# Seven half-size products in place of eight for four more projections of a hybrid decoder step

### What is the reference?

```python
def mixer_layer(h, pos, s5_h0, ssd_s0, conv_buf, ret_s0, p):
    xn = rmsnorm(h, p['norm1_w'])
    proj = xn @ p['w_in']          # 1024 x 9232
    u, z, xbc, dt, q, k, v, g, gates = jnp.split(proj, split_at, axis=-1)
    ...                            # S5 mixer -> y_a
    y_b = gated_group_rmsnorm(y_ssd, z, p['ssd_norm_w']) @ p['w_ssd_out']
    ...                            # retention -> y_c
    gate = jax.nn.sigmoid(gates.reshape(bsz, L, 3, D_MODEL))
    merged = gate[:, :, 0] * y_a + gate[:, :, 1] * y_b + gate[:, :, 2] * y_c
    h = h + merged @ p['w_out']
    hn = rmsnorm(h, p['norm2_w'])
    h = h + jnp.square(jax.nn.relu(hn @ p['w_mlp_up'])) @ p['w_mlp_down']

def gated_group_rmsnorm(y, z, w):  # 4 groups of 256 channels
    yf = y * jax.nn.silu(z)
    yg = yf.reshape(yf.shape[:-1] + (4, 256))
    yg = yg * lax.rsqrt(jnp.mean(yg * yg, axis=-1, keepdims=True) + EPS)
    return yg.reshape(yf.shape) * w
```

### Which lines change?

The units z, gate1, ssdo and wo are done in chunks of 256 output columns by the same seven products as the MLP, in both layers. One function, `fast_chunk`, now does all of them. The token sums of xn are formed by GpSimd early in the layer and serve z and gate1; those of SSD's normalised output and of the merged sum are formed by VectorE in halves. The weight sums of gate1 and ssdo (S1 to S4) are all formed by GpSimd; those of z, wo and the MLP stay split between VectorE and GpSimd. The folds of all four are on VectorE. The reciprocal roots of the SSD norm are spread over the partitions by four TensorE matmuls into PSUM in place of four GpSimd broadcasts. The merge of gate2 moves from the gate2 and gate1 units into ssdo. Some tables leave the constants: the scale of the rotated keys goes into the drain, the causal mask is narrower, and the expansion matrix is replaced by a broadcast of the identity. The diff, cut to its core:

```diff
+FAST = [{"z", "gate1", "ssdo", "wo"}, {"z", "gate1", "ssdo", "wo"}]
+SUMS_ON_DVE = {"z", "wo", "mlp"}
+NOT_DRAINED = {"ssdo"}
...
+                def fast_chunk(key, rhs, ts, opens=True, closes=True, alone=True, before=None):
+
+                    lyr, name, c = key
+                    n, c = CHUNK[key], c % RING
+                    place = sums[:, n % 2, :, :, :]
+                    t1, t2, t4, t3 = ts
+                    operands = {M1: (quad(c, 0, 0), token_quad(rhs, 0, 0)), M2: (quad(c, 0, 1), token_quad(rhs, 1, 0)),
+                                M6: (place[:, 1, :, :], t2), M5: (place[:, 0, :, :], t1),
+                                M7: (quad(c, 1, 0), t3), M4: (quad(c, 1, 1), t4),
+                                M3: (place[:, 2, :, :], token_quad(rhs, 1, 1))}
+                    chunk_landed(pe, key)
+                    for i, (left, right) in operands.items():
+                        if opens and i in OPENS_BANK:
+                            use_ended(pe, BANK_BEFORE[key][PRODUCT_PLACE[i][0]])
+                        if i == M6:
+                            pe.wait_ge(s2_ready, n + 1)
+                        elif i == M7:
+                            pe.wait_ge(s3_ready, n + 1)
+                        elif i == M3:
+                            pe.wait_ge(s4_ready, n + 1)
+                        for k in range(4):
+                            if before:
+                                before(i, k)
+                            mm = pe.matmul(product(i), left[:, k, :], right[:, k, :],
+                                           start=opens and k == 0 and (alone or i in OPENS_BANK),
+                                           stop=closes and k == 3 and (alone or i in CLOSES_BANK))
+                        if i == M3:
+                            mm.then_inc(chunk_done, 1)
+                        elif closes and i in (M1, M6, M7):
+                            mm.then_inc(products, 1)
+
+                def tokens(t):
+                    return [t[:, i, :, :] for i in range(4)]
 
                 def prep(lyr):
                     s = of_layer[lyr]
@@ -622,7 +676,7 @@
...
-                    def in_z(b):
-                        if b == 2:
-                            s5_toeplitz(1)
-                        elif b == 5:
-                            s5_outputs(1)
-                    unit("z", xn, before=in_z)
+                    def in_z(c):
+                        def before(i, k):
+                            if k > 0:
+                                return
+                            if c == 0 and i == M6:
+                                layer_wait(pe, lyr, "t_xn_ready", 1)
+                            elif c == 0 and i == M5:
+                                s5_toeplitz(1)
+                            elif c == 2 and i == M5:
+                                s5_outputs(1)
+                        return before
+
+                    for c in range(RING):
+                        fast_chunk((lyr, "z", c), xn, tokens(t_x), before=in_z(c))
...
-                        mm = pe.matmul(o[:, 96 + 17 * b:96 + 17 * b + 17], expand[0:HEADS, b, :], dts[:, DT_RHS, 0:17],
-                                       start=True, stop=True)
+                        for h2 in range(2):
+                            hd = 2 * b + h2
+                            mm = pe.matmul(o[64 * h2:64 * h2 + 64, 96 + 17 * b:96 + 17 * b + 17],
+                                           ident[0:HEADS, hd:hd + 1].to_broadcast([HEADS, HEAD_DIM]), dts[:, DT_RHS, 0:17],
+                                           start=True, stop=True)
...
-                    unit("gate1", xn, before=lambda b: group_means("sn") if b == 5 else None)
-                    unit("ssdo", xc[:, :, 0:TOK], ready="ssd_norm")
-                    unit("wo", m_, ready="merged")
+
+                    def root_rows():
+
+                        layer_wait(pe, lyr, "roots", 2)
+                        for hh in range(4):
+                            o = open_fill(f"sr{hh}")
+                            close_fill(pe.matmul(o[:, 0:TOK], ident[:, 32 * hh:32 * hh + 1].to_broadcast([P, P]), roots,
+                                                 start=True, stop=True), f"sr{hh}")
+
+                    def in_gate1(c):
+                        def before(i, k):
+                            if c == 1 and i == M7 and k == 0:
+                                group_means("sn")
+                            elif c == 2 and i == M7 and k == 0:
+                                root_rows()
+                        return before
+
+                    for c in range(RING):
+                        fast_chunk((lyr, "gate1", c), xn, tokens(t_x), before=in_gate1(c))
+
+                    def first_ssdo(i, k):
+                        if i == M1:
+                            drained(pe, f"sr{k}")
+                        elif i == M6 and k % 2 == 0:
+                            layer_wait(pe, lyr, "t_xc_ready", k // 2 + 1)
+
+                    for c in range(RING):
+                        fast_chunk((lyr, "ssdo", c), xc[:, 0:NB, 0:TOK], tokens(t_xc), before=first_ssdo if c == 0 else None)
+
+                    def first_wo(i, k):
+                        if i == M1:
+                            layer_wait(pe, lyr, "merged", k + 1)
+                        elif i == M6 and k % 2 == 0:
+                            layer_wait(pe, lyr, "t_m_ready", k // 2 + 1)
+
+                    for c in range(RING):
+                        fast_chunk((lyr, "wo", c), m_, tokens(t_m), before=first_wo if c == 0 else None)
...
-                    def z_block(b, ps):
-                        copy(zg[:, b, :], ps, 0.5)
-                        return tanh(m_[:, b, :], ps)
-
-                    def in_z(b):
-                        if b == 0:
-                            act.wait_ge(s["newst_ready"], 1)
-                            filled(act, "K1")
-                        elif b == 2:
-                            keep_toeplitz(1)
-                        elif b == 5:
-                            keep_outputs(1)
-                            load_state(0)
-                    drain_unit(lyr, "z", z_block, before=in_z)
+                    def z_tanh(c):
+                        act.wait_ge(combined, 3 * GROUP[lyr, "z", c] + 3)
+                        tanh(pair_at(O_M, c), pair_at(O_ZG, c)).then_inc(act_drained, 1)
+
+                    act.wait_ge(s["newst_ready"], 1)
+                    filled(act, "K1")
+                    keep_toeplitz(1)
+                    z_tanh(0)
+                    z_tanh(1)
+                    keep_outputs(1)
+                    load_state(0)
+                    z_tanh(2)
+                    z_tanh(3)
...
+                    def gate1_first(c):
+                        keep_first(GROUP[lyr, "gate1", c], O_QK + PAIR * c)
+
+                    def gate1_tanh(c):
+                        act.wait_ge(combined, 3 * GROUP[lyr, "gate1", c] + 3)
+                        tanh(pair_at(O_QK, c), pair_at(O_QK, c)).then_inc(act_drained, 1)
+
+                    gate1_first(0)
+                    for k in range(NB):
+                        act.wait_ge(s["ssd_yz"], PER_LAYER["ssd_yz"] * lyr + k + 1)
+                        nc.scalar.activation(sq8[:, k, :], xc[:, k, 0:TOK], ACT.Square).then_inc(s["ssdsq"], 1)
+                    gate1_first(1)
+                    gate1_tanh(0)
+                    root_mean(lyr, roots, "sn", 2 * P)
+                    gate1_first(2)
+                    gate1_tanh(1)
+                    gate1_first(3)
+                    gate1_tanh(2)
+                    gate1_tanh(3)
+                    for c in range(RING):
+                        keep_first(GROUP[lyr, "ssdo", c], O_U + PAIR * c)
+                    layer_wait(act, lyr, "merged", 4)
+                    for c in range(RING):
+                        keep_first(GROUP[lyr, "wo", c], O_U + PAIR * c)
...
+                def weight_sums(key):
+
+                    n, c, place = CHUNK[key], key[2] % RING, sums[:, CHUNK[key] % 2, :, :, :]
+                    chunk_landed(dve, key)
                     if n >= 2:
-                        layer_wait(dve, lyr, "chunk_done", n - 1)
-                    else:
-                        dve.wait_ge(proj_filled, block_at(lyr, "ssdo") + 8)
-                    place = sums[:, n % 2, :, :, :]
-                    V.tensor_tensor(place[:, 0, :, :], quad(n % RING, 1, 0), quad(n % RING, 1, 1), ALU.add)\
-                        .then_inc(s["s12_ready"], 1)
-                    layer_wait(dve, lyr, "s12_ready", 2 * n + 1)
-                    V.tensor_tensor(place[:, 1, :, :], place[:, 0, :, :], quad(n % RING, 0, 0), ALU.subtract)\
-                        .then_inc(s["s12_ready"], 1)
+                        dve.wait_ge(chunk_done, n - 1)
+                    if n >= 1:
...
+                def parts(at):
+
```

(221 more changed lines are left out.)

301 lines of the change are left out of this document (108 added, 193 removed).

### What does the profiler show before the change?

One profiled execution on the slowest core, in us unless ns is written; L12 is line 12 of the kernel. 1 busy time (PEld: TensorE's weight loads), 2 busy tenths in 40 slices (PEclk: granted clock), 3 DMA queues, 4 the chain that ended last, 5 costly groups with the idle time before them and its releaser, 6 DMA issues.

```text
span 1514.3 us, 23934 instructions
## 1 busy us (share of the span) xinstructions
PE 1483.1 (98%) x9302; PEld 1320.1 (87%) x9302; DVE 924.7 (61%) x2519; ACT 457.8 (30%) x1176; POOL 423.6 (28%) x456
## 2 busy tenths in 40 slices
PE   9999999999999999899999999999999999999997
PEld 7888888888778899799998888888887888999997
DVE  3968984595675246688536549618847742564434
ACT  2114444642343122210011352444524421222001
POOL 0002820021220026365420047000213200376642
PEclk9999999999999999899999999999999999999999
DMA  9533423496476459344464434234954844555541
GB/s 269 159 112 112 142 84 112 114 288 209 131 217 208 143 170 209 112 140 165 150 214 142 131 118 142 89 106 136 321 166 133 257 158 158 157 168 167 167 168 57
DMA packets 294453, 242.28 MB, mean 160 GB/s; under 512 B 31966, under 2 KB 292942, under 8 KB 293982
## 3 DMA queue, kind: packets, MB, share of 16 engines
q1 hardware_dynamic: 209392, 200.46, 42.0%
q10 hardware_dynamic: 84948, 40.29, 9.9%
HBM read 219.87 MB, written 21.12 MB: 159 GB/s over the span
## 4 chain that ended last, share of the span: by engine, by line
PE 80%; DVE 14%; ACT 2%; ACTq 1%; issue 1%; DMA 1%; POOL 0%; DVEq 0%
PE psum L629 46%; PE psum L957 24%; PE psum L653 2%; ACT arena L998 2%; PE psum L708 1%; PE psum L710 1%; DVE arena L1767 1%; PE psum L597 1%; PE psum L707 1%; DVE arena L1849 1%; PE psum L873 1%; DVE arena L1718 1%; DVE arena L1650 1%; DVE arena L1639 1%; PE psum L691 1%
## 5 line engine op out<-in xcount | busy, mean ns | idle before, releaser
L629 PE MATMUL psum<-arena 128*128 128x264 f32 x3840 | 872.9, 387 | 2.0 <-ACT arena L998 2.0
L629 PEld LDWEIGHTS psum<-arena 128*128 128x128 f32 x3840 | 725.9, 190 | 134.8 <-ACT arena L998 3.3
L957 PE MATMUL psum<-arena 128*128 128x132 f32 x3584 | 409.1, 276 | 0.2 <-ACT arena L998 0.2
L957 PEld LDWEIGHTS psum<-arena 128*128 128x128 f32 x3584 | 408.0, 190 | 0.5 <-issue 0.3
L998 ACT ACTIVATE arena<-psum 128x264 f32<-128x264 f32 (+13 forms) x532 | 202.2, 403 | 542.3 <-PE psum L629 260.6
L2279 POOL TENSOR_TENSOR arena<-arena 128x512 f32<-128x512 f32 x64 | 110.8, 1731 | 276.1 <-DVE arena L1665 276.1
L998 ACT ACTIVATE arena<-arena 128x128 f32<-128x128 f32 (+2 forms) x297 | 107.4, 436 | 112.1 <-DVE arena L2046 45.7
L2234 POOL PARTITION_BROADCAST arena<-arena x32 | 43.1, 1348 | 306.0 <-DMA arena<-sample_rows 204.5
L1849 DVE SCALAR_TENSOR_TENSOR arena<-arena 128x128 f32<-128x128 f32 x256 | 84.6, 402 | 21.5 <-ACT arena L998 19.7
L1665 DVE TENSOR_TENSOR arena<-arena 128x512 f32<-128x512 f32 x64 | 53.4, 835 | 51.8 <-PE psum L957 51.4
L2283 POOL TENSOR_TENSOR arena<-arena 128x512 f32<-128x512 f32 x64 | 83.6, 1306 | 0.0
(11 more groups left out here) (268 smaller groups left out, 1360.3 us busy)
## 6 DMA issues: line engine op xcount, KB each, us to landing
arena<-in_w_in SPq DMA_DIRECT2D x80, 1024.0 KB, 5.2
arena<-in_w_mlp_up SPq DMA_DIRECT2D x32, 1024.0 KB, 5.4
arena<-in_w_mlp_down SPq DMA_DIRECT2D x32, 1024.0 KB, 5.1
arena<-in_w_s_out SPq DMA_DIRECT2D x16, 1024.0 KB, 5.6
arena<-in_state_ret ACTq DMA_DIRECT2D x16, 512.0 KB, 7.3
out_new_ret_s<-arena ACTq DMA_DIRECT2D x16, 512.0 KB, 7.6
arena<-in_state_ssd ACTq DMA_DIRECT2D x16, 512.0 KB, 5.2
arena<-in_w_ret_out SPq DMA_DIRECT2D x8, 1024.0 KB, 5.2
```

Of the source, the lines that this page charges most:

```text
L629: mm = pe.matmul(banks[b % 4][:, 0:TOK], ring[:, c, k, (b % 2) * P:(b % 2) * P + P], rhs[:, k, :], start=(k == 0), stop=(k == 7))
L957: mm = pe.matmul(product(i), left[:, k, :], right[:, k, :], start=opens and k == 0 and (up or i in OPENS_BANK), stop=closes and k == 3 and ...
```

### What were the times without the change?

| | |
|---|---|
| time, median of 3 runs | 1514.72 us (1514.64 to 1515.04) |
| profiled execution, own time | 1516.13 us |
| its span | 1514.3 us |
| TensorE busy | 1483.1 us (98%) |
| TensorE weight loads busy | 1320.1 us (87%) |
| VectorE busy | 924.7 us (61%) |
| ScalarE busy | 457.8 us (30%) |
| GpSimd busy | 423.6 us (28%) |
| projection matmuls, line 629 | 3840 records, 872.9 us |
| Strassen matmuls, line 957 | 3584 records, 409.1 us |
| chain that ended last | PE 80%, DVE 14% |

### What did the forecast say?

TensorE was taken to bound the kernel, busy 98% of the span. Projections save 23.4 us; root matmuls cost 3.6, SSD out waits 4, hand-overs 6: about 10 us less, 1505 us, between 1497 and 1515.

### What happened to the run time?

The kernel now needs 1.8% more time.

The kernel takes 1540.69 us (median of 4 runs, 1539.52 to 1543.79) beside 1514.68 us before (1512.41 to 1515.04). The ratio is 1.0179, 95% interval 1.0162 to 1.0195: slower by 1.8%, where 0.6% faster was forecast.

A forecast was written before the change was run, and what follows sets the result against it.

The forecast's parts named there:

- The gain on TensorE: In the four projections of both layers: 2.9 us less for each of eight projections, 23.4 us together.
- The four matmuls that spread the roots of the SSD norm: Added on TensorE in each layer: 0.45 us per matmul, 3.6 us together.
- The hand-over from SSD out to the last projection: After SSD out's last chunk, VectorE's fold, merges and token sums make TensorE wait: 3 us per layer.
- the 2 us of waits inside SSD out: In SSD out, VectorE's nearly full work, hindered by GpSimd, makes TensorE wait some 2 us per layer.
- The step that failed: In SSD out: GpSimd and VectorE hinder each other, priced at some 2 us of TensorE waits per layer.
- GpSimd itself just keeps up: Four GpSimd weight sums take about 6.1 us of a chunk's 6.4, so GpSimd keeps pace with TensorE.
- The rival that the prediction named: Most VectorE and GpSimd sums serialise in gate1, SSD out, last projection: 5 us more each per layer, about 1530 us; no own chance.
- slower: The whole kernel takes over 0.2% longer than before; chance 0.09.

### Why was the prediction wrong?

It forecast 1505 us, and the kernel took 1540.7. The main cause: while a GpSimd operation on SBUF runs, a VectorE operation that takes both operands from SBUF is held off until it ends (1.32 us for a state advance of the SSD scan beside a sum, 0.27 alone), and the change put GpSimd's weight sums beside VectorE work that TensorE waits behind. With those sums of gate1 and SSD out left out but for one element each, and everything else in place, the kernel took 1503.8 us; with them it took 1540.7. In layer 0 the stretch from gate1 to the end of the last projection took 98.9 us with them, 81.2 without, 86.5 before the change.

- The gain on TensorE was right. A projection by Strassen was to take 25.7 us in place of 28.7; z's 224 matmul records took 25.9. In the kernel the gain is some 2.3 us per layer for z, since 0.9 us more of waiting follows behind it.
- The four matmuls that spread the roots of the SSD norm were right: 1.8 us per layer expected, 1.94 measured.
- The hand-over from SSD out to the last projection was to cost 3 us per layer and cost 1.5, and the 2 us of waits inside SSD out were 2.4.
- **The step that failed** was the price of the hindrance between GpSimd and VectorE: some 2 us of TensorE waits per layer, in SSD out alone. There it was about right, but in layer 0 GpSimd's sums for gate1 and SSD out cost 17.7 us in all (98.9 less 81.2). That GpSimd itself just keeps up was right: no wait of TensorE in the four projections ends with a sum of GpSimd. The prediction had a row in which a VectorE sum took 1.51 us in place of 0.42 beside a GpSimd sum, and drew no more than those 2 us from it. It is the rate: eight state advances took 10.55 us in place of 2.19. And it asked only where VectorE would be full, not what VectorE still had to do when gate1 begins. Gate1's sums run beside the end of the SSD scan, which gate1's first fold waits behind: 7.6 us of waits of TensorE there in each layer. Where gate1 hands over to SSD out, for which nothing was in the sum, another 3.8 us came by token sums that GpSimd held off (1.17 and 1.40 us in place of 0.44) and by the normalising behind them.
- Not in the sum either: TensorE's clock. Behind the 6 us wait in gate1 it stood near its lower level (a granted clock of 0.55), and 24 matmul records took 5.65 us in place of 2.87. It is a consequence: without the sums the wait and the slow stretch are both gone.
- Nor the token sums of xn on GpSimd at the start of the layer, 4.0 us in layer 0. With them on VectorE TensorE's wait of 6.4 us there was 2.1 again, and the kernel took 1534.95 us, a ratio of 1.0150 to the kernel before in place of 1.0179; the intervals of the two ratios overlap.
- That the kernel without those sums comes so close to the forecast (1503.8 beside 1505) is in part luck: that run has no hindrance in SSD out, which was priced at 2 us per layer, and a hand-over of 1.5 us and not 3; the 4.0 us at the start and the smaller gain of z take most of it back.

The rival that the prediction named, VectorE and GpSimd serialising on most of their sums in gate1, SSD out and the last projection, is what happened in its mechanism, though at other places: in layer 0 it cost 7.6 us of waits and 2.8 of clock in gate1 and 6.2 us of waits in SSD out, and the last projection lost only the hand-over of 1.5. Its terms, 5 us at three places in two layers, add up to 1535 us and not to its 1530; the kernel took 1540.7, and "slower" had a chance of 0.09. That VectorE's added work by itself does it is ruled out: with the sums left out VectorE still did all of that work in the 1503.8 us, and moving half of the sums to VectorE made the kernel faster (1526.8 us). That sums beside VectorE's work do it by themselves is shown from the other side: 16 unused additions on GpSimd in each layer beside the end of the SSD scan made the kernel before take 1534.6 us in place of 1513.7.

### What carries over to other kernels?

Before work goes to GpSimd, list the VectorE operations with both operands in SBUF that will run beside it, price them at one per GpSimd operation, and follow what TensorE waits for behind them; an engine's idle share says nothing about that. Where both must run, give GpSimd its sums in a stretch in which VectorE works on PSUM or is ahead (no run here managed that for gate1: held back until the end of the SSD scan, they made TensorE wait 4.0 us and the kernel take 1534.2 us), or do the projection the ordinary way: with Strassen for z and the last projection alone the kernel took 1506.9 us, 0.47% less than before.

### What did the runs show of the hardware?

- VectorE got through one operation with both operands in SBUF per GpSimd operation, for all three kinds tried: 1.32 us each beside weight sums of 1.3 us, 0.68 beside copies of 0.72, 0.54 beside additions of 0.58. A fold with one operand in PSUM took 0.43 us beside a sum, as alone. The scan's reductions, also with two operands in SBUF, got through in pairs: beside the unused additions they took 1.31 to 1.35 and 0.28 us in turn, alone 0.29.
- A wait of 2.9 us ahead of the small S5 output matmuls was followed by 24 us at the lower clock (granted 0.50 to 0.51), one of 6.0 us among Strassen chunks by a window of 6 us at 0.55. The Trainium skill has in "TensorE: Matmul & The Clock Gate", section "What's actually happening", that the slow state is the default and that activity releases it; the fall behind these two waits agrees, but over the 24 us TensorE's records are busy almost without a gap and the clock stays down, and no run here shows why.
- After GpSimd's last row broadcast its first addition began only 6.9 to 7.8 us later, in the changed kernel and in the one before with additions, with nothing to wait for in the latter. Copies followed the broadcasts at once (0.07 us).
